# Sums of token blocks moved into the second product of slab one and shared between GpSimd and VectorE

**Profile.** The page is one execution under the profiler, slowest core; times in us unless marked ns, Lnnn a source line. Parts: engine busy times, 40 slices in busy tenths (PEclk is TensorE's granted clock), DMA queues, the critical chain, the costliest instruction groups (busy, mean ns, idle before and its releaser), DMA issues.

```text
span 3228.6 us, 44972 instructions
## 1 busy us (share of the span) xinstructions
PE 3195.0 (99%) x16214; PEld 2678.0 (83%) x16214; DVE 1971.2 (61%) x2794; ACT 1271.1 (39%) x1734; POOL 422.2 (13%) x366
## 2 busy tenths in 40 slices
PE   9999999989999999999989999999999999999998
PEld 7788888879998788888879998768888888878887
DVE  8455567575557455567585555566665744586656
ACT  4433343334443433333334453354332523453423
POOL 2100000142221100000132222051000101320001
PEclk9999999999999999999999999999999999999999
DMA  7256325323333156324423332202322332123232
GB/s 265 72 170 201 124 91 182 124 85 98 99 104 98 60 163 208 131 91 167 142 82 98 105 98 96 79 27 98 102 95 97 106 97 93 51 79 98 98 98 78
DMA packets 100037, 359.24 MB, mean 111 GB/s; under 512 B 11056, under 2 KB 13360, under 8 KB 99760
## 3 DMA queue, kind: packets, MB, share of 16 engines
q1 hardware_dynamic: 98960, 354.08, 33.3%
q0 software_dynamic: 928, 3.17, 0.3%
HBM read 355.11 MB, written 2.10 MB: 111 GB/s over the span
## 4 chain that ended last, share of the span: by engine, by line
PE 97%; DVE 2%; ACT 0%; DVEq 0%; DMA 0%; issue 0%; SPq 0%; ACTq 0%; POOL 0%; POOLq 0%
PE pb L692 22%; PE pb L694 22%; PE pb L693 22%; PE pb L1007 7%; PE pb L724 2%; PE pb L725 2%; PE pb L728 2%; PE pb L764 2%; PE pb L763 2%; PE pb L762 2%; PE pb L1115 1%; PE pb L1490 1%; PE pb L1492 1%; PE pb L1491 1%; PE pb L983 1%; PE pb L1105 1%
## 5 line engine op out<-in xcount | busy, mean ns | idle before, releaser
L1562 ACT ACTIVATE hi<-raw 128x1024 fp32r<-128x1024 f32 x500 | 524.7, 1056 | 851.2 <-PE pb L694 545.5
L2184 DVE TENSOR_TENSOR lo<-raw,hi 128x1024 fp32r<-128x1024 f32 (+1 forms) x500 | 620.0, 1246 | 327.4 <-ACT hi L1562 302.4
L692 PE MATMUL pb<-yH,hi 128*128 128x512 f32 (+1 forms) x1664 | 644.3, 387 | 0.0
L693 PE MATMUL pb<-yL,hi 128*128 128x512 f32 (+1 forms) x1664 | 644.0, 387 | 0.0
L694 PE MATMUL pb<-yH,lo 128*128 128x512 f32 (+1 forms) x1664 | 643.9, 387 | 0.0
L692 PE MATMUL pb<-hH,hi 128*128 128x512 f32 x1128 | 444.9, 394 | 18.8 <-DVE lo L2184 18.8
L693 PE MATMUL pb<-hL,hi 128*128 128x512 f32 x1128 | 442.2, 392 | 0.0
L694 PE MATMUL pb<-hH,lo 128*128 128x512 f32 x1128 | 442.1, 392 | 0.0
L693 PEld LDWEIGHTS pb<-yL,hi 128*128 128x128 f32 x1664 | 312.6, 188 | 63.6
L694 PEld LDWEIGHTS pb<-yH,lo 128*128 128x128 f32 x1664 | 312.5, 188 | 63.5
L692 PEld LDWEIGHTS pb<-yH,hi 128*128 128x128 f32 x1664 | 312.5, 188 | 63.4
(11 more groups left out here) (486 smaller groups left out, 5316.1 us busy)
## 6 DMA issues: line engine op xcount, KB each, us to landing
raw<-stream SPq DMA_DIRECT2D x648, 512.0 KB, 3.4
yF<-first SPq DMA_DIRECT2D x8, 512.0 KB, 12.6
act<-first SPq DMA_DIRECT2D x8, 512.0 KB, 16.0
x<-xT SPq DMA_DIRECT2D x4, 512.0 KB, 7.2
outT<-act SPq DMA_DIRECT2D x7, 256.0 KB, 2.2
act<-crow POOLq DMA_DIRECT2D x2, 512.0 KB, 5.8
tab<-decay SPq DMA_DIRECT2D x1, 1024.0 KB, 7.3
scr<-ws POOLq DMA_DIRECT2D x2, 256.0 KB, 3.0
```

What stands on the lines that cost most here:

```text
L692: pe.matmul(out, whi, ahi, start=first, stop=False)
L693: pe.matmul(out, whi, alo, start=False, stop=False)
L1562: act.activation(hi[:, s], raw[:, s], ACT.Copy).then_inc(hi_ready, 1)
L2184: dve.tensor_tensor(lo[:, s, 0:width], raw[:, s, 0:width], hi[:, s, 0:width].bitcast(F32), ALU.subtract).then_inc(lo_ready, 1)
```

**Timings so far.**

| what | value |
|---|---|
| median of 3 runs | 3230.75 us (3230.31 to 3231.54) |
| profiled execution, its own time | 3230.28 us |
| its span in the profile | 3228.6 us |
| busy in the span: PE / DVE / ACT / POOL | 99% / 61% / 39% / 13% |
| mean granted TensorE clock | 0.996 of full speed |

**Reference program.**

```
for l in range(DEPTH):                       # DEPTH = 2
    ...
    h2 = rms_norm(x, norm2[l]) * (1.0 + sc2) + sh2
    hidden = jnp.square(jax.nn.relu(h2 @ w_ff1[l]))   # 1024 -> 4096
    x = x + gt2 * (hidden @ w_ff2[l])                 # 4096 -> 1024
```

**Modification.** POOL's token sums no longer start when `hL` is complete. They wait for a new semaphore `t_go`, which DVE gives when slab one's squared relu is done. POOL now makes `t_raw[3]` and `t_raw[2]` (five instructions); DVE makes `t_raw[1]` and `t_raw[4]` (five instructions, `token_part`), in pieces between its steps of `down_slab` for slab one. `token_hi` moves on ACT into the fourth step of `down_slab`, and `token_lo` on DVE into the fifth. `t_raw[2]` is now made from `t_raw[3]` instead of from `t_raw[1]`.

```diff
@@ @@
             def token_sums(l):
 
-                pool.wait_ge(h_ready, KT - POOL_RESTS + 16 * (2 * l + 1))
-                b = lambda n, k, t: (hH, hL)[n][:, KH[k], TH[t]].bitcast(F32)
-                pool.tensor_tensor(t_raw[1], b(0, 0, 1), b(0, 0, 0), ALU.subtract)
-                pool.tensor_tensor(t_raw[3], b(0, 1, 1), b(0, 0, 1), ALU.subtract)
-                pool.tensor_tensor(t_part[0], b(1, 0, 1), b(1, 0, 0), ALU.subtract)
-                pool.tensor_tensor(t_part[1], b(1, 1, 1), b(1, 0, 1), ALU.subtract)
+                pool.wait_ge(t_go, l + 1)
+                pool.tensor_tensor(t_raw[3], h_part(0, 1, 1), h_part(0, 0, 1), ALU.subtract)
+                pool.tensor_tensor(t_part[1], h_part(1, 1, 1), h_part(1, 0, 1), ALU.subtract)
                 pool.drain()
-                pool.tensor_tensor(t_raw[1], t_raw[1], t_part[0], ALU.add)
                 pool.tensor_tensor(t_raw[3], t_raw[3], t_part[1], ALU.add)
                 pool.drain()
-                pool.tensor_tensor(t_raw[2], b(0, 1, 1), t_raw[1], ALU.subtract)
+                pool.tensor_tensor(t_raw[2], t_raw[3], h_part(0, 0, 0), ALU.add)
                 pool.drain()
-                pool.tensor_tensor(t_raw[2], t_raw[2], b(1, 1, 1), ALU.add)
-                pool.drain()
-                pool.tensor_tensor(t_raw[4], b(0, 1, 0), t_raw[2], ALU.subtract)
-                pool.drain()
-                pool.tensor_tensor(t_raw[4], t_raw[4], b(1, 1, 0), ALU.add)
+                pool.tensor_tensor(t_raw[2], t_raw[2], h_part(1, 0, 0), ALU.add)
                 pool.drain().then_inc(t_sums, 1)
@@ @@
             def token_hi(l):
 
                 act.wait_ge(t_sums, l + 1)
+                act.wait_ge(t_own, l + 1)
@@ @@
                     elif n == 6:
                         for part in range(3):
                             fast_hi(l, j, 0, part)
+                    if j == 1 and n == 3:
+                        token_hi(l)
                     act.wait_ge(tile_done, done.next())
@@ @@
                 tiles_T(8, lambda i, s: to_st(s), peel=True)
-                token_hi(l)
                 for j in FAST_SLABS:
@@ @@
+            def token_part(l, n):
+
+                if n == 0:
+                    dve.tensor_tensor(t_raw[1], h_part(0, 0, 1), h_part(0, 0, 0), ALU.subtract)
+                    dve.tensor_tensor(t_part[0], h_part(1, 0, 1), h_part(1, 0, 0), ALU.subtract)
+                    dve.drain()
+                elif n == 1:
+                    dve.tensor_tensor(t_raw[1], t_raw[1], t_part[0], ALU.add)
+                elif n == 2:
+                    dve.wait_ge(t_sums, l + 1)
+                    dve.tensor_tensor(t_raw[4], h_part(0, 1, 0), t_raw[2], ALU.subtract)
+                    dve.drain()
+                    dve.tensor_tensor(t_raw[4], t_raw[4], h_part(1, 1, 0), ALU.add)
+                    dve.drain().then_inc(t_own, 1)
+                elif n == 4:
+                    token_lo(l)
@@ @@
                     elif n == 6:
                         fast_lo(l, j, 0)
+                    if j == 1:
+                        token_part(l, n)
                     drained.next()
@@ @@
                 tiles_T(8, hidden, peel=True)
-                token_lo(l)
+                dve.sem_inc(t_go, 1)
                 for j in FAST_SLABS:
```

More of the change, by code:

```diff
@@ L284, in build @@
         t_part = [quarters(act3[:, 20 + 2 * n:22 + 2 * n]) for n in range(2)]
+        h_part = lambda n, k, t: (hH, hL)[n][:, KH[k], TH[t]].bitcast(F32)
         tokH = [None, hH[:, KH[0], TH[1]]] + [quarters(halved[:, 4 * n - 8:4 * n - 6]) for n in range(2, 5)]
@@ L348, in build @@
         x_added = sem("x_added")
+        t_go = sem("t_go")
         t_sums = sem("t_sums")
+        t_own = sem("t_own")
         t_hi = sem("t_hi")
```

**Effect.** The edit saved 0.83% of the run time.

The changed kernel takes 3203.8 us (median of 4 runs, 3203.03 to 3204.09) against 3230.53 for the kernel before beside it: a ratio of 0.9917, 95% interval 0.9902 to 0.9932. The prediction was 3202.5. The gain is 26.7 us, and the mean granted clock rose from 0.996 to 0.999. The profiled execution took 3203.51 us with a span of 3201.8.

What follows compares the result with a forecast made beforehand. PE, busy 99%, was held by late `lo` tiles in slab one's first product, behind POOL's sums. 3230.28 - 28.65 + 0.5 = 3202.1; with the median 0.47 above, 3202.5 us was predicted, range 3199.5 to 3213 (some 0.84).

Steps and rivals of the forecast that it cites:

- 28.65 us: Slab one's first product, both layers: the whole loss against 5.44 us a tile, 14.89 and 13.76, all taken back.
- the 9.9 us behind the waits: Slab one's first product: loss beyond the listed waits, put down to slow clock, about 2.5 us for each of four.
- the 18.8 alone: PE's four listed waits for `lo` in slab one's first product; the gain's lower bound if slow clock had another cause.
- Rival C: Slab one: `lo` is slow for a reason other than POOL, waits stay, time 3230 us; chance 0.05.
- The turn: Second product: POOL sum and DVE instruction alternate, 3.34 us by the trace; 3.63 by the skill's rule, some 3205.
- The chain: Second product: serial sums through `token_hi`, `token_lo`, `w_sums` to `fast_lo`, arriving within 0 to 1 us of PE's need.
- zero: The moment ACT starts to empty slab one's eighth tile, from which the second product's times are counted.
- The adds to `x`: Second product, on DVE: 0.75 us each, taken as not blocked by POOL.
- The charge of 0.5 us: First fast group: 0.25 us a layer added because the sums' results arrive close to PE's need.
- POOL goes straight on: After the first group's weight sums POOL makes the second group's, so each `lo` may find 1.3 us of POOL ahead.
- A: First fast group: sums' results come later, PE waits for `fast_lo`; 3213 moderate, 3223 at the bound; chance 0.22.
- B: Same first-group `lo`: results so late that the kernel is slower than before, 3237 us and more; chance 0.03.

Runs made afterwards that it cites:

- experiment 2: The changed kernel with POOL's five sums put back beside slab one's first product: 3219.65 us, ratio 0.9967.
- (3): The kernel before with POOL's ten token sums left out and four zero fills in their place: 3202.87 us, ratio 0.9914.
- experiment 4: The kernel before with POOL's ten token sums replaced by 24 zero fills that read nothing: 3201.86 us, ratio 0.9913.
- experiment 1: The changed kernel with all ten token sums left on POOL, but waiting for `t_go`: 3219.8 us, ratio 0.9968.
- experiment 5: The changed kernel with `token_hi` and `token_lo` put off to the seventh step of the second product: 3217.21 us, ratio 0.9957.
- Experiment 6: The changed kernel with all ten sums on DVE in the second product's first three steps, none on POOL: 3202.34 us, ratio 0.9912.
- the step later: The changed kernel with DVE's pieces, `token_hi` and `token_lo` each one step of the second product later: 3202.8 us, ratio 0.9914.

**Why the prediction was right.**

**Slab one: right in size and cause.** The step took back all of 28.65 us, and 28.65 came back. The choice in it was to count the 9.9 us behind the waits as part of the price and not the 18.8 alone. The rows after show it: where PE no longer waits, four tiles take 21.76 us and the clock is 1.00. That POOL's sums are the cause is shown from three sides: half the sums left half the waits (experiment 2), none left none (3), and POOL as busy with fills left none (4). Rival C falls with that.

**The turn: 3.34, not 3.63.** The sum went by the trace's own turn and weighed it against the whole-instruction rule of the Trainium skill, "SBUF — State Buffer", section "Who interferes with whom". In the changed kernel POOL's last three sums again start 3.34 apart. The rule is right in kind, since DVE's 1.22 became 3.41; the two rows overlap by some 0.3, so that a turn is 2.40 + 0.94. The turns of 3.63 that would have made the time 3205 by that estimate were not there.

**The chain: right to within 1 us.** Forecast and measured, from zero: POOL done 19.8 and 18.8; DVE's sums 23.7 and 24.1; `token_lo` 34.5 and 35.2; `w_sums` 40.2 and 40.9. The adds to `x` were not blocked, as taken. Inside it the order of the turns was other than forecast: POOL began 1 us early, beside DVE's first `lo` and not behind it, and so one sum of DVE's (701.62 + 3.41 = 705.03) ended behind POOL's last one. The same turns in another order end at about the same time, so that 23.7 held although its two parts missed and cancelled: POOL's end by 1.0, and what DVE had left then by 1.4 (5.3 for 3.9). Without this working, experiment 1 would have looked as good as the change: there the same chain is 12.8 us later at POOL, and PE waits.

**The charge of 0.5 us: right in kind, small in size, and at another place.** I charged 0.25 a layer at the first group. There the loss is nothing; it came to 0.33 in each layer at the end of the second group, by way of POOL's second set of weight sums, which I had gone past with "POOL goes straight on". Against the forecast of the profiled execution, 3202.1, its 3203.51 is 1.4 too long: 0.2 is this term (0.7 instead of 0.5), 0.7 the late start of that execution. Of the last 0.5 most is lost, by the same comparison of matmuls, at three places far behind the change: 0.14 and 0.07 in later slabs of the two layers, 0.12 in the second block. Why is open. (The sum itself, 3202.1 + 0.47, gives 3202.6; 3202.5 was put down.)

**Rivals A and B.** A's mechanism was made on purpose twice, and its price stood as stated: a wait plus the slow clock behind it, 4.9 + 2.4 and 4.9 + 2.1 in the two layers of experiment 5, 5.8 + 1.9 and 5.7 + 3.1 in those of experiment 1, where I had put 2.5 behind each. B would have needed such a loss of some 17 us a layer; experiment 1, with all ten sums in the chain, lost 7.7 and 8.8.

**What the sharing is worth.** My steps priced the split as it stood and did not ask what all ten sums on DVE would take. Experiment 6 shows that the split does not relieve DVE: a POOL sum keeps DVE from its next instruction for nearly as long as it runs (1.22 becomes 3.41), longer than DVE needs to make the sum itself. The gain is the move out of slab one; the sharing is only better than leaving all ten on POOL. Of the kernels that still make the sums, all ten on DVE and the step later are the fastest that were tried, within 0.1 us of each other and 1.4 to 1.5 under the changed kernel on the same chip; all ten on DVE is 27.9 under the kernel before.

**What to carry to other kernels.**

Price a stall as the time of the stage against its undisturbed pace, and not by the list of waits: here the waits were 18.8 of 28.65 us. Before work goes to POOL, see whether DVE runs two-input work beside it: where both read tiles they take turns, and a sum of 2.40 on POOL cost DVE some 2.2 us of waiting, more than the 1.22 that it saved. When work is moved into a stage with room, count the chain to its consumer and one consumer further; here the first was met and the next paid.

**What the runs showed of the hardware.**

Fills on POOL leave DVE's two-input instructions as they are (1.22 and 0.69) and make a rounding copy about two to three times as long (0.78 to 1.22 instead of 0.43, experiment 4). An add on DVE with one input in PSUM ran at 0.75 inside a POOL sum of 3.20. And sums on POOL that take turns with DVE show 3.2 to 3.4 us in the profile where 2.40 is their work: the duration of one row is then the length of a turn.
